# A transformer layer with 32 experts on one core: the gate vector spread one product later, the row blocks regrouped, a new order of the last experts

### What does this kernel compute?

```
h = rmsnorm(x, norm2_g) * (1 + sc2) + sh2        # sc2, sh2, g2: slices of silu(c) @ w_ada + b_ada
x = x + g2 * hier_moe(h, ...)                    # the gate vector g2 has 2048 elements
return rmsnorm(x, final_g)

def hier_moe(...):                               # 2 of 32 experts for each token
    for e in range(N_EXPERTS):
        hid = jax.nn.silu(ht @ w_gate[e]) * (ht @ w_up[e])     # 2048 -> 512
        out = out + gates[:, e:e + 1] * (hid @ w_down[e])      # 512 -> 2048
```

### Which lines change?

The spreading of g2 moves from behind the first `gate_up` to behind the second one, and its copies by ScalarE with it; for this the first group of experts stands ahead of the loop on TensorE and ScalarE. VectorE does the 16 last row blocks four by four ahead of its first four copies (t = 1, 3, 5, 7), and none ahead of the last four. In every group `scatter` of the first two experts stands ahead of the fourth `gate_up` instead of behind it; the fourth `down` writes PSUM banks 0 and 1 instead of 4 and 5, and so waits for no `result`. In the final norm ScalarE calls the square root once on a dummy ahead of the squares, does all eight squares, and then both roots; VectorE forms both sums ahead of both scalings.

```diff
--- before.py
+++ after.py
@@ -744,15 +744,17 @@
                 A.activation(hTc[:, t, :], PS[:, t % 4, :], ACT.Identity, scale=A2[:, t:t + 1],
                              bias=B2[:, t:t + 1]).then_inc(hg_act, 1)
 
-            act.wait_ge(fin_ps, 1)
-            for b in range(4):
-                A.activation(g2b[:, 512 * b:512 * b + 512], PS[:, 4 + b, :], ACT.Copy).then_inc(fin_ok, 1)
+            def gate_evac():
+
+                act.wait_ge(fin_ps, 1)
+                for b in range(4):
+                    A.activation(g2b[:, 512 * b:512 * b + 512], PS[:, 4 + b, :], ACT.Copy).then_inc(fin_ok, 1)
 
             def selT_evac(p):
                 act.wait_ge(st_ps, p + 1)
                 A.activation(selT, PS[:, 2, 0:T], ACT.Copy).then_inc(selT_ok, 1)
 
-            def expert_group(q):
+            def expert_group(q, spread=False):
 
                 def exp_gate(i):
                     act.wait_ge(pe_chunk, PE0 + 24 * q + GU_END[i])
@@ -767,15 +769,18 @@
                 exp_gate(0)
                 selT_evac(2 * q)
                 exp_gate(1)
+                if spread:
+                    gate_evac()
                 hidT_evac(0)
                 exp_gate(2)
                 hidT_evac(1)
+                hidT_evac(2)
                 exp_gate(3)
-                hidT_evac(2)
                 selT_evac(2 * q + 1)
                 hidT_evac(3)
 
-            with act.Fori(0, E // 4) as g:
+            expert_group(0, True)
+            with act.Fori(1, E // 4) as g:
                 expert_group(g)
             act.wait_ge(routed, 1)
             n_over = act.value_load(ovi[0:1, 0:1], min_val=0, max_val=1)
@@ -785,12 +790,14 @@
                         expert_group(E // 4 * r + g)
                 act.wait_ge(acc_ok, 4 * E * ROUNDS + 1)
 
+            A.activation(dmy, dmy, ACT.Sqrt)
             for h in range(H):
                 for ch in range(4):
                     act.wait_ge(acc_ok, 8 * (E // 2 - 1) + 4 * h + ch + 2)
                     A.activation(sqr, acc[:, h, 512 * ch:512 * ch + 512], ACT.Square,
                                  accum_out=part[:, h, ch:ch + 1]).then_inc(f_ms, 1)
                     act.wait_ge(f_ms, 4 * h + ch + 1)
+            for h in range(H):
                 act.wait_ge(f_rt, h + 1)
                 A.activation(rstd[:, h:h + 1], rstd[:, h:h + 1], ACT.Sqrt).then_inc(f_r, 1)
 
@@ -1122,29 +1129,31 @@
             def result(g, i):
 
                 dve.wait_ge(pe_chunk, PE0 + 24 * g + DN_END[i])
+                bank = 0 if i == 3 else 4
                 ydv = yd.rearrange("p (i q n) -> p i q n", i=2, q=2)
                 g2v = g2b.rearrange("p (i q n) -> p i q n", i=2, q=2)
                 for q in range(2):
                     rows = slice(64 * q, 64 * q + 64)
-                    V.tensor_tensor(ydv[64 * (i % 2):64 * (i % 2) + 64, :, q, :], PS[rows, 4:6, :],
+                    V.tensor_tensor(ydv[64 * (i % 2):64 * (i % 2) + 64, :, q, :], PS[rows, bank:bank + 2, :],
                                     g2v[rows, :, q, :], ALU.mult).then_inc(yd_ok, 1)
 
             build_sel(0, 0)
             for t in range(1, KT, 2):
-                row()
-                row()
+                if t < 9:
+                    for _ in range(4):
+                        row()
                 dve.wait_ge(ga_ps, t + 1)
                 if t == 1:
                     dve.wait_ge(ab2_in, 32)
                 V.tensor_scalar(hTc[:, t, :], PS[:, t % 4, :], A2[:, t:t + 1], B2[:, t:t + 1], ALU.mult,
                                 ALU.add).then_inc(hg_dve, 1)
             assert row_at[0] == len(ROWS)
-            dve.wait_ge(fin_ok, 4)
 
             def expert_group(g, q, n):
 
                 silu_up(q, 0)
                 silu_up(q, 1)
+                dve.wait_ge(fin_ok, 4)
                 result(q, 0)
                 silu_up(q, 2)
                 result(q, 1)
@@ -1448,7 +1458,7 @@
                                       start=(k == 0), stop=(k == KT - 1))
                     last.then_inc(pe_chunk, 2)
 
-            def expert_group(g, n):
+            def expert_group(g, n, spread=False):
 
                 def hid_transpose(i):
                     pe.wait_ge(hid_ok, 4 * g + i + 1)
@@ -1458,44 +1468,53 @@
 
                 def down(i):
                     pe.wait_ge(hidT_ok, 4 * g + i + 1)
-                    if i % 2:
-                        pe.wait_ge(yd_ok, 8 * g + 2 * i)
+                    bank = 0 if i == 3 else 4
+                    if i == 1:
+                        pe.wait_ge(yd_ok, 8 * g + 2)
                     for j in range(2):
                         w = slot(chunk_at(g, DN_AT[i] + j)).rearrange("p (b n) -> p b n", b=2)
                         for b in range(2):
                             for i2 in range(2):
                                 for q in range(2):
                                     ch = 2 * i2 + q
-                                    last = mm(PS[64 * q:64 * q + 64, 4 + i2, :], hidT[:, b, 64 * j:64 * j + 64],
+                                    last = mm(PS[64 * q:64 * q + 64, bank + i2, :], hidT[:, b, 64 * j:64 * j + 64],
                                               w[:, b, 512 * ch:512 * ch + 512], start=(j + b == 0), stop=(j + b == 2))
                         last.then_inc(pe_chunk, 1)
 
                 pe.wait_ge(sel_ok, 2 * n + 2)
                 sel_transpose(2 * g, 0)
                 gate_up(g, 1)
+                if spread:
+                    spread_gate()
                 hid_transpose(0)
+                if spread:
+                    pe.wait_ge(fin_ok, 4)
                 down(0)
                 gate_up(g, 2)
                 hid_transpose(1)
                 down(1)
-                gate_up(g, 3)
                 hid_transpose(2)
                 scatter(2 * g)
+                gate_up(g, 3)
                 sel_transpose(2 * g + 1, 1)
                 down(2)
                 hid_transpose(3)
                 down(3)
                 scatter(2 * g + 1)
 
+            def spread_gate():
+
+                pe.wait_ge(rows_ok, len(ROWS))
+                pe.wait_ge(brow_in, 16)
+                for b in range(4):
+                    mm(PS[:, 4 + b, :], ones, g2b[:, 512 * b:512 * b + 512], start=True, stop=False)
+                    last = mm(PS[:, 4 + b, :], ones[0:1, :], brow[:, 512 * b:512 * b + 512], start=False, stop=True)
+                last.then_inc(fin_ps, 1)
+
             gate_up(0, 0)
-            pe.wait_ge(rows_ok, len(ROWS))
-            pe.wait_ge(brow_in, 16)
-            for b in range(4):
-                mm(PS[:, 4 + b, :], ones, g2b[:, 512 * b:512 * b + 512], start=True, stop=False)
-                last = mm(PS[:, 4 + b, :], ones[0:1, :], brow[:, 512 * b:512 * b + 512], start=False, stop=True)
-            last.then_inc(fin_ps, 1)
-            pe.wait_ge(fin_ok, 4)
-            with pe.Fori(0, E // 4 - 1) as g:
+            expert_group(0, 0, True)
+            gate_up(1, 0)
+            with pe.Fori(1, E // 4 - 1) as g:
                 expert_group(g, g)
                 gate_up(g + 1, 0)
             expert_group(E // 4 - 1, E // 4 - 1)
```

### What did one profiled run look like?

One profiled execution on the slowest core, in us unless ns is written; L12 is line 12 of the kernel. 1 busy time (PEld: TensorE's weight loads), 2 busy tenths in 40 slices (PEclk: granted clock), 3 DMA queues, 4 the chain that ended last, 5 costly groups with the idle time before them and its releaser, 6 DMA issues.

```text
span 1497.5 us, 14865 instructions
## 1 busy us (share of the span) xinstructions
PE 1336.6 (89%) x5779; PEld 679.9 (45%) x5779; DVE 675.5 (45%) x1043; ACT 143.6 (10%) x394; POOL 56.7 (4%) x67
## 2 busy tenths in 40 slices
PE   3799999988999889989889889789889899989985
PEld 2778778777888533323323323223223233322331
DVE  6737787495997822332242152142232333232234
ACT  2120000095000200000000000000000000000002
POOL 1000000012000000000000000000000000000000
PEclk9899999999999899999999999999999999998998
DMA  9999999923999878999999999999999999999992
GB/s 346 399 399 402 400 363 352 365 76 100 352 390 409 330 291 341 425 425 426 425 430 425 426 428 427 424 428 427 425 426 426 427 425 427 427 425 426 427 423 87
DMA packets 101051, 569.02 MB, mean 380 GB/s; under 512 B 5104, under 2 KB 23792, under 8 KB 67600
## 3 DMA queue, kind: packets, MB, share of 16 engines
q1 hardware_dynamic: 100480, 567.67, 93.1%
q0 software_dynamic: 528, 0.78, 0.3%
HBM read 566.27 MB, written 2.16 MB: 380 GB/s over the span
## 4 chain that ended last, share of the span: by engine, by line
PE 72%; DMA 18%; DVE 4%; issue 3%; ACT 2%; SPq 0%; DVEq 0%; ACTq 0%
PE PS L1446 22%; DMA ring<-in_w_up 17%; PE PS L1469 11%; PE PS L1244 11%; PE PS L1428 8%; PE PS L1353 6%; PE PS L1249 4%; PE PS L1336 2%; PE PS L1410 2%; DVE W L1129 1%; DMA ring<-in_w_ada 1%; PE PS L1219 1%; DVE W L828 1%; PE PS L1271 1%; PE PS L1291 0%
## 5 line engine op out<-in xcount | busy, mean ns | idle before, releaser
L1446 PE MATMUL PS<-ring,W 128*64 128x512 f32 x1024 | 241.9, 631 | 32.0 <-DMA ring<-in_w_up 32.0
L1469 PE MATMUL PS<-ring,W 128*64 128x512 f32 x1024 | 233.5, 609 | 27.1 <-DVE W L1129 15.4
L1446 PE MATMUL PS<-ring,gysq 128*64 128x512 f32 x1024 | 229.1, 604 | 15.3 <-DMA ring<-in_w_up 11.4
L828 DVE SCALAR_TENSOR_TENSOR W<-ring,sm,W 128x1024 f32<-128x1024 f32 x180 | 230.7, 1282 | 17.0 <-DMA ring<-in_w_ada 4.3
L1107 DVE TENSOR_TENSOR r<-r,PS 128x512 f32<-128x512 f32 x128 | 88.0, 687 | 194.5 <-PE PS L1428 194.5
L1244 PE MATMUL PS<-r,ring 128*128 128x256 f32 x768 | 168.6, 382 | 1.7 <-ACT r L622 1.7
L1112 DVE TENSOR_SCALAR W<-W 128x256 f32<-128x256 f32 x32 | 21.4, 669 | 324.5 <-ACT W L761 324.5
L1446 PEld LDWEIGHTS PS<-ring,W 128*64 128x64 f32 x1024 | 82.0, 145 | 186.1 <-issue 186.1
L1244 PEld LDWEIGHTS PS<-r,ring 128*128 128x128 f32 x768 | 147.0, 192 | 23.3 <-ACT r L622 1.8
L1446 PEld LDWEIGHTS PS<-ring,gysq 128*64 128x64 f32 x1024 | 78.2, 139 | 164.1 <-issue 164.1
L1469 PEld LDWEIGHTS PS<-ring,W 128*64 128x64 f32 x1024 | 76.2, 140 | 163.3 <-issue 144.8
(11 more groups left out here) (232 smaller groups left out, 776.0 us busy)
## 6 DMA issues: line engine op xcount, KB each, us to landing
ring<-in_w_gate SPq DMA_DIRECT2D x64, 2048.0 KB, 24.9
ring<-in_w_up SPq DMA_DIRECT2D x64, 2048.0 KB, 26.9
ring<-in_w_down SPq DMA_DIRECT2D x64, 2048.0 KB, 25.9
ring<-in_w_ada SPq DMA_DIRECT2D x32, 2048.0 KB, 14.6
ring<-in_w_qkv SPq DMA_DIRECT2D x17, 2048.0 KB, 14.7
ring<-in_w_ada SPq DMA_DIRECT2D x32, 1024.0 KB, 16.3
ring<-in_w_o SPq DMA_DIRECT2D x8, 2048.0 KB, 13.8
ring<-u_scr SPq DMA_DIRECT2D x2, 2048.0 KB, 13.6
```

The costliest lines, as they stand in the source:

```text
L828: ins = V.scalar_tensor_tensor(total, w, cT[:, t:t + 1], total, ALU.mult, ALU.add)
L1446: last = mm(PS[64 * j:64 * j + 64, i % 2, :].rearrange("p (m n) -> p m n", m=2), hE[i % 2][:, k], w[:, :, t, 256 * j:256 * j + 256], start ...
L1469: last = mm(PS[64 * q:64 * q + 64, 4 + i2, :], hidT[:, b, 64 * j:64 * j + 64], w[:, b, 512 * ch:512 * ch + 512], start=(j + b == 0), stop= ...
```

### How long did it take before?

| what | value |
|---|---|
| median of 3 runs | 1499.29 us |
| the profiled execution | 1499.59 us, span 1497.5 us |
| TensorE matmul busy | 1336.6 us (89%) |
| VectorE busy | 675.5 us (45%) |
| ScalarE busy | 143.6 us (10%) |
| HBM read | 566.27 MB, 380 GB/s over the span |
| one row block on VectorE (L828) | 1.28 us mean |
| one gathered tile copied by VectorE (L1139) | 0.81 us |
| eight matmuls that spread g2 (L1494, L1495) | 551.75 to 560.24 us |
| idle of TensorE ahead of L1446, ended by the load of w_up | 32.0 and 11.4 us |

### Faster or slower?

The kernel needs nearly the same time, 0.26% less.

The changed kernel takes 1495.45 us (median of 8 runs, 1494.7 to 1501.56) against 1500.13 us of the kernel before (8 runs, 1499.2 to 1501.44): a ratio, estimated over all runs, of 0.9974, 95% interval 0.9962 to 0.9987. It is faster, by 3.9 us (0.26%) by the ratio and 4.7 us by the medians, where 11.4 us were forecast; the median lies just outside the forecast range. Five of the eight runs lie between 1494.7 and 1495.9 us, three between 1498.7 and 1501.6 us. The profiled execution took 1495.87 us, with a span of 1494.1 us (1497.5 us before).

A forecast was written before the change was run, and what follows sets the result against it. The prediction took the expert loop as bound by the weight stream (426 GB/s). Its gains of 2 us at the start, 7.6 us at the end and 1.8 us in the norm sum to 11.4 us, thus 1488 us, range 1483 to 1495 us.

The forecast's parts named there:

- The loop is bound by the weight stream, so only the start and the end count: Expert loop: stream moves 426 GB/s with queues full; TensorE work counts only before about 580 us and behind the last slot.
- The moved spreading gives the second product's slots back 8 to 10 us earlier: Start: moving the 11.5 us of spreading from between the first two products frees the second's slots about 8 to 10 us earlier.
- The gather ends 1 to 4 us later: Start: with row blocks in fours the last tiles follow TensorE, so the gather ends 1 to 4 us later.
- the net gain of 2 us at the start: Start: what remains of the earlier slots after the later gather and the ring running empty for a moment, 2 us.
- The early scatter empties the ring for a moment in the first group: First group: spreading delays the first down product, scatter (7.67 us plus about 2.5 us wait) the fourth gate and up product.
- The strongest rival: the ring empties in each of the eight groups: All groups: early scatter empties the ring 2 us each, 16 us lost, time 1504 us; slower by over 0.2% given 0.03.
- The end gains 7.6 us: Behind the last slot: the last down product's second half follows that slot, ending near 1466.4 instead of 1474.1 us, 7.6 us earlier.
- The norm gains 1.8 us: Final norm: the 1.28 us table load and four late squares leave the path, scalings follow one another; about 1.8 us gained.

### Why was the prediction wrong in size?

The direction held; the time, 1495.45 us against a forecast of 1488 us and a range from 1483 us to 1495 us, did not. The main cause: doing the last 16 row blocks four by four ahead of the gather's first copies costs 6 to 7 us, where the forecast had counted 1 to 4 us of later gather for it. With the row blocks two by two again and all the rest of the change kept, the kernel took 1489.26 us; with the old place of the spreading the same difference is 7.2 us (1494.15 against 1501.31 us). That 1489.26 us lies close to the forecast of 1488 us is chance, as the forecast was made for the kernel with fours.

Of the forecast 11.4 us the profiled spans show 3.4 us. The 8 us that are missing are 5.1 us at the start (2 us of gain forecast, 3.1 us of loss measured), 0.7 us up to the last down product, 1.7 us in the last scatter and 0.5 us in the norm and the stores.

| kernel | time | mean of the stream, 500 to 700 us | end of the stream | from there to the span's end |
|---|---|---|---|---|
| before | 1500.13 us | 368 GB/s | 1462.8 us | 34.7 us |
| changed | 1495.45 us | 363 GB/s | 1465.9 us | 28.2 us |
| changed, row blocks in twos | 1489.26 us | 376 GB/s | 1460.5 us | 27.2 us |
| changed, first group in the old order | 1491.85 us | 368 GB/s | 1464.1 us | 27.0 us |
| changed, spreading in the old place | 1501.31 us | 352 GB/s | 1470.5 us | 28.8 us |
| order and norm alone | 1494.15 us | 368 GB/s | 1463.6 us | 28.5 us |

(The end of the stream is read from DMA shares in stretches of 5 us. The times come from several sessions, in which the kernel before had medians of 1500.13 to 1500.58 us. Three of the eight runs of the changed kernel took 1498.7 us or more, so differences against it come out up to 2.4 us otherwise when they are formed from the ratios to the kernel before.)

Step by step:

- *The loop is bound by the weight stream, so only the start and the end count.* Held, as far as the table shows. What the start loses shifts the stream's end, and the piece behind it is 27.0 to 28.8 us in the five kernels with the new order against 34.7 us before. The 1.8 us between the five stay open.
- *The moved spreading gives the second product's slots back 8 to 10 us earlier.* They came 6.2 us earlier (the first of them was loaded again at 566.3 instead of 572.5 us), because the first product itself began 5.7 us later. With the row blocks in twos they came 11.9 us earlier (560.6 us). The move was worth 5.9 us of time (1501.31 to 1495.45 us) with the row blocks in fours, and 4.9 us (1494.15 to 1489.26 us) with them in twos.
- *The gather ends 1 to 4 us later.* This is the step that failed, and with it the net gain of 2 us at the start, which turned into a stream that ends 3.1 us later. The gather ended 5.7 us later (538.9 instead of 533.2 us); 0.5 us of that was there when it began, and against the kernel with the row blocks in twos it is 4.4 us. Before the change two row blocks (2.66 us) and a copy (0.81 us) took VectorE 3.43 us for two tiles, without a pause. TensorE needs as long, 3.43 us for two tiles: that is the distance of VectorE's last copies of the changed kernel, when VectorE only waits for TensorE. Both engines were full at once. With four row blocks ahead of a copy VectorE needs 6.1 us, and TensorE waits for the copy that gives it a PSUM bank (2.04 and 0.58 us of idle time, and matmuls drawn out in between); then VectorE has no row blocks left, and TensorE alone needs 8.97 us for the last five tiles. The row blocks ended only 4 us earlier (528.3 instead of 532.3 us), which does not pay for that. The prediction names this mechanism, that the last tiles then follow TensorE, but shows no price for them; the mis-sized term of its sum is the 1 to 4 us, against 5.7 us measured.

  The delay then grew: the first product, which follows the gather, took 16.96 us with the row blocks in fours and 15.65 us with them in twos, at a mean granted clock of 0.82 instead of 0.89. With the spreading in its old place it was 16.84 against 15.65 us. But with the first group in the old order and the row blocks in fours it took 15.53 us, so the fours do not always bring this part.

  The trace shows 0.86 us for each of a tile's two matmuls (3.43 us for four of them). The FP8 and Floating Point Precision page of the Trainium skill (TensorE Precision Notes) says that a true FP32 product makes four passes through the array. At 2.4 GHz four passes of 512 columns are 0.85 us, an estimate from that page of the Trainium skill; the trace agrees.
- *Not a term of the prediction: row blocks in fours free their slots earlier.* They did (the last of the four was loaded again at 528.3 instead of 532.3 us), to no use: the stream then stood at 3 GB/s from 540 to 550 us, as the next slots wait for the first product.
- *The early scatter empties the ring for a moment in the first group.* It did; the prediction gave it no size of its own. There were two dips, at 630 to 640 and 670 to 680 us (384 and 331 GB/s). With the first group alone in the old order the kernel took 1491.85 us, a span 3.0 us shorter. The early scatter waits 2.26 us for `result`, which the fourth product used to hide, and a scatter of that group ran at a lower clock (9.31 instead of 7.67 us). With the spreading in its old place and the row blocks in twos the same early scatter left no dip, so in these runs this cost came only with the spreading and the scatter moved together. The moved spreading with twos and the first group in the old order was not run.
- *The strongest rival: the ring empties in each of the eight groups.* Did not happen: after 780 us the changed kernel's stream moves 425 or 426 GB/s in every stretch of 60 or 120 us up to 1440 us, and 426 or 427 before the change.
- *The end gains 7.6 us.* The last down product ended 6.9 us sooner after the stream's end (4.4 instead of 11.3 us). What was not foreseen is that the last scatter then takes 9.37 us instead of 7.67 us, at a granted clock of 0.81, so 1.7 us were given back. Why the clock falls there stays open; all five kernels with the new order show it, and the two with the old order do not.
- *The norm gains 1.8 us.* From the last addition to the last scaling 2.25 us were gained; the stores, now issued closer together, end 0.95 us later behind it, which leaves 1.3 us. The norm alone on the old kernel gave 1497.6 us, with an interval of the ratio from 0.9972 to 1.0003, which leaves a gain open; its trace ends 10.8 instead of 12.4 us after the last addition. The table load took 1.28 us. ScalarE: Activation LUTs of the Trainium skill (What ACT_TABLE_LOAD costs) puts the load itself at about 1283 ns, the same for every set; the trace agrees. The same section of the Trainium skill also says that a switch costs a drain of about 1380 ns on top, which no run here shows by itself.

### What carries over to other kernels?

Where two engines take turns on a few PSUM banks, price both for the same pair of tiles before work is bunched on one of them: here bunching made first VectorE and then TensorE the limit, and times that had overlapped partly added up. A slot freed 4 us earlier brought nothing here, as the stream then waited for another event, the first product. In a kernel bound by a stream, split the time at the stream's end, and read start and end as two separate accounts.

### What did the runs show of the hardware?

The granted clock of TensorE changed the price of the same work by up to a factor of 1.9. In the run with the first group in the old order, the spreading's matmuls took 1.05 us for a pair of records until 576.3 us and 2.00 us from there on; these are its two levels, 2.4 and 1.2 GHz. By the profile TensorE was busy without a break from 570 to 580 us, at a mean granted clock of 0.81, so the fall did not follow a wait in that stretch. TensorE: Matmul & The Clock Gate of the Trainium skill (Part 1) says that the gate passes all pulses or half of them, and the ratio here agrees (2.00 against 1.05 us). The same part of the Trainium skill also says that activity releases the throttle; the clock's fall in a stretch of 100% busy time does not bear this out there. In all five kernels with the new order of the products the last scatter took 9.1 to 9.4 us, in the two with the old order 7.67 us.
